# A two-layer hybrid trunk: layer 1's q, k, v from raw x with the norm applied afterwards, a buffer of their own for the merged tokens' high halves, and output products amid the cross-attention's softmax

## The edit

Layer 1's q, k and v are computed from x times the norm's weight, without the root mean square; the sums of squares for the norm run inside q, ahead of its last two chunks. The reciprocal root is multiplied into the cosine and sine tables for q and k, and, turned by two transposes, into v as it is evacuated; u and all later products use the normed tokens as before. The loads of the gating tensors move behind v in layer 1. The merged tokens' high halves get a buffer of their own, so that the first two of four are cut before the last branch products, and the split of `br21` stands in its usual place. The cross-attention's second query evacuation goes to VectorE, the first piece of `xq1` is split earlier, and the first half of the output's chunks is multiplied around the transposes of the last two heads' probabilities. All but the first item is done in both layers.

```diff
...
             + [("wo", 4), ("xtok", 4), ("xq", 2), ("xs", 2), ("xq", 2, 2), ("xpt", 2), ("xs", 2, 2), ("xpv", 2),
-               ("xpt", 2, 2), ("xpv", 2, 2), ("xo", 3), ("htok", 2), ("xo", 1, 3), ("htok", 2, 2), ("router", 1)])
+               ("xo", 2), ("xpt", 2, 2), ("xpv", 2, 2), ("xo", 1, 2), ("htok", 2), ("xo", 1, 3), ("htok", 2, 2), ("router", 1)])
+LATER_JOBS = [("q", 2), ("norm0", 1), ("k", 1), ("rtok", 1)] + MIX_JOBS[2:]
...
+        raw_hi = over("raw_hi", arena_at, 6536, KC, T)
+        raw_lo = over("raw_lo", arena_at, 8584, KC, T)
+        mix_rstd_tok = small[:, 84:86]
...
+        merged_hi = over("merged_hi", arena_at, 8584, KC, T)
...
-        xn_hi = over("xn_hi", arena_at, 8576, KC, T)
...
+                            gating_loads(0)
+                    if name == "cx" and layer:
+                        sp.wait_ge(S["acc_ready"], JOB[layer, "v", 0][1])
                         gating_loads(layer)
...
                     split_to(layer, "q", 0)
-                    x_norm(layer, "norm0", True)
+                    for i in range(4):
+                        act.wait_ge(S["x_ready"], 4 * n_x[0] + i + 1)
+                        for k in (2 * i, 2 * i + 1):
+                            link(act.activation(raw_hi[:, k, :], xT[:, k, :], ACT.Copy, scale=vec[:, layer, ROW_MIX + k:ROW_MIX + k + 1]))
+                        act.sem_inc(S["raw_high"], 1)
+                    x_squares()
+                    x_root(layer, "norm0")
+                    split_to(layer, "kv", 0, ahead=1)
                 for i in range(2):
                     split_to(layer, "q", i)
                     evac(layer, "q", i, qraw[:, 2 * i:2 * i + 2, :], "qraw_ready")
+                if layer:
+                    x_high()
                 split_to(layer, "kv", 0)
                 evac(layer, "k", 0, kraw[:, 0, :], "qraw_ready", view=lambda a: a[:, 0:T])
-                evac(layer, "v", 0, vtok[:, 0:2, :], "v_ready", view=lambda a: a.rearrange("p (t c) -> p t c", t=2)[:, :, P:])
+                if layer:
+                    acc = job_wait(act, layer, "rtok")
+                    link(act.copy(mix_rstd_tok, acc[:, 0:2 * P].rearrange("p (t q) -> p t q", t=TB)[:, :, 0]))
+                    act.sem_inc(free(layer, "rtok"), 1)
+                    acc = job_wait(act, layer, "v").rearrange("p (t c) -> p t c", t=2)
+                    for tb in range(TB):
+                        link(act.activation(vtok[:, tb, :], acc[:, tb, P:], ACT.Copy, scale=mix_rstd_tok[:, tb:tb + 1]))
+                    act.sem_inc(free(layer, "v"), 1)
+                    act.sem_inc(S["v_ready"], 1)
+                else:
+                    evac(layer, "v", 0, vtok[:, 0:2, :], "v_ready", view=lambda a: a.rearrange("p (t c) -> p t c", t=2)[:, :, P:])
...
+                def merged_high(i):
+
+                    act.wait_ge(S["merged_full"], 4 * layer + i + 1)
+                    post(act.copy(merged_hi[:, 2 * i:2 * i + 2, :], merged[:, 2 * i:2 * i + 2, :]), "merged_high")
...
+                        if (i, h) == (1, 1):
+                            act.wait_ge(S["acc_ready"], JOB[layer, "br01", 1][1])
+                            merged_high(0)
+                            merged_high(1)
                         for j in range(2) if (i, h) != (2, 1) else ():
                             split_to(layer, f"br{i}{h}", j)
 
-                act.wait_ge(S["acc_ready"], JOB[layer, "gate21", 1][1])
-                for i in range(4):
-                    if i == 2:
-                        split_to(layer, "br21", 0)
-                        split_to(layer, "br21", 1)
-                    act.wait_ge(S["merged_full"], 4 * layer + i + 1)
-                    post(act.copy(h_hi[:, 2 * i:2 * i + 2, :], merged[:, 2 * i:2 * i + 2, :]), "merged_high")
+                split_to(layer, "br21", 0)
+                split_to(layer, "br21", 1)
+                merged_high(2)
+                merged_high(3)
                 act.wait_ge(S["acc_ready"], JOB[layer, "br21", 1][1])
-                act.wait_ge(S["merged_high"], 4 * layer + 4)
...
                     for k in (2 * i, 2 * i + 1):
-                        link(act.activation(xn_hi[:, k, :], xT[:, k, :], ACT.Copy, scale=vec[:, layer, ROW_XN + k:ROW_XN + k + 1]))
+                        link(act.activation(h_hi[:, k, :], xT[:, k, :], ACT.Copy, scale=vec[:, layer, ROW_XN + k:ROW_XN + k + 1]))
                     act.sem_inc(S["h_high"], 1)
                 n_x[0] += 1
+                split_to(layer, "xq1", 0, ahead=0)
...
-                    evac(layer, "xq", i, qxT[:, 2 * i:2 * i + 2, :], "qx_ready")
                     if i == 1:
                         split_to(layer, "xq0", 1)
+                    else:
+                        evac(layer, "xq", i, qxT[:, 2 * i:2 * i + 2, :], "qx_ready")
...
-            def norm(col, layer, split_low, invert=True):
...
-                    if i == 2 and not invert:
-                        split_to(0, "xv1", 0, ahead=0)
+                    if i == 2 and between:
+                        split_to(layer, *between, ahead=0)
...
-                norm(ROW_MIX, layer, True, layer > 0)
+                if layer:
+                    split_to(layer, "kv", 0, ahead=0)
+                norm(ROW_MIX, layer, True, layer > 0, ("u" if layer else "xv1", 0))
                 if layer == 0:
                     split_to(0, "xv1", 1, ahead=0)
+                else:
+                    link(dve.tensor_tensor(cosT[:, :], cosT[:, :], rstd, ALU.mult))
+                    link(dve.tensor_tensor(sinT[:, :], sinT[:, :], rstd, ALU.mult))
...
-                    post(dve.tensor_tensor(merged_lo[:, part, :], merged[:, part, :], h_hi[:, part, :].bitcast(F32),
+                    post(dve.tensor_tensor(merged_lo[:, part, :], merged[:, part, :], merged_hi[:, part, :].bitcast(F32),
                                            ALU.subtract), "merged_ready")
 
                 for h in range(2):
                     for i in range(3):
+                        if (i, h) == (2, 1):
+                            merged_part(0)
+                            merged_part(1)
                         for j in range(2):
                             split_to(layer, f"gate{i}{h}", j)
                         for j in range(2):
-                            if (i, h) != (2, 1):
-                                split_to(layer, f"br{i}{h}", j)
-                            elif j == 0:
-                                merged_part(0)
-                                merged_part(1)
-                            else:
-                                split_to(layer, "br21", 0)
+                            split_to(layer, f"br{i}{h}", j)
                             acc = job_wait(dve, layer, f"br{i}{h}", j)
                             dve.wait_ge(S["sig_ready"], n + 1)
                             c0 = 4 * h + 2 * j
...
                             if i == 2:
                                 dve.sem_inc(S["merged_full"], 1)
                             n += 1
-                split_to(layer, "br21", 1)
...
                         link(dve.scalar_tensor_tensor(h_lo[:, k, :], xT[:, k, :], vec[:, layer, ROW_XN + k:ROW_XN + k + 1],
-                                                      xn_hi[:, k, :].bitcast(F32), ALU.mult, ALU.subtract))
+                                                      h_hi[:, k, :].bitcast(F32), ALU.mult, ALU.subtract))
...
                 for i in range(4):
...
                         x_low(i - 1)
                     add_x(layer, "wo", i)
                 x_low(3)
+                split_to(layer, "xq1", 0, ahead=0)
...
-                split_to(layer, "xq0", 0)
+                acc = job_wait(dve, layer, "xq", 1)
+                post(dve.tensor_copy(qxT[:, 2:4, :], two(acc)), "qx_second")
+                dve.sem_inc(free(layer, "xq", 1), 1)
                 split_to(layer, "xq0", 1)
...
                 scale(2)
+                o_part(0)
                 scale(3)
-                for i in range(4):
+                for i in range(1, 4):
                     o_part(i)
...
+                def raw_low(i):
+
+                    dve.wait_ge(S["raw_high"], i + 1)
+                    for k in (2 * i, 2 * i + 1):
+                        link(dve.scalar_tensor_tensor(raw_lo[:, k, :], xT[:, k, :], vec[:, layer + 1, ROW_MIX + k:ROW_MIX + k + 1],
+                                                      raw_hi[:, k, :].bitcast(F32), ALU.mult, ALU.subtract))
+                    dve.sem_inc(S["raw_ready"], 1)
+
                 if layer + 1 < L:
                     split_to(layer + 1, "q", 0, ahead=0)
-                for i in range(4):
-                    add_x(layer, "moe", i)
-                    if i:
-                        pair_sums(i - 1)
-                pair_sums(3)
-                if layer + 1 < L:
+                    add_x(layer, "moe", 0)
+                    add_x(layer, "moe", 1)
+                    raw_low(0)
+                    add_x(layer, "moe", 2)
```

(114 more changed lines are left out.)

## What the kernel has to compute

```python
def rms_norm(x, g):
    xf = x.astype(jnp.float32)
    y = xf * lax.rsqrt(jnp.mean(xf * xf, axis=-1, keepdims=True) + EPS)
    return (y * g.astype(jnp.float32)).astype(x.dtype)
...
def memory_cross_attention(h, m, w_q, w_kv, w_o):
    ...
    s = jnp.einsum('bshd,bmhd->bhsm', q, k).astype(jnp.float32) * (X_HEAD_DIM ** -0.5)
    p = jax.nn.softmax(s, axis=-1).astype(v.dtype)
    o = jnp.einsum('bhsm,bmhd->bshd', p, v).reshape(bsz, seq, D_MODEL)
    return o @ w_o
...
    for l in range(DEPTH):
        h = rms_norm(x, mix_norm[l])
        q, k, v, u, vg, cx, cb, cc, gl = split_columns(h @ w_in[l])
        q = apply_rope(q.reshape(bsz, seq, A_HEADS, A_HEAD_DIM), positions)
        k = apply_rope(k.reshape(bsz, seq, A_KV_HEADS, A_HEAD_DIM), positions)
...
        merged = (gates[:, :, 0] * (y_a @ w_branch[l, 0])
                  + gates[:, :, 1] * (y_b @ w_branch[l, 1])
                  + gates[:, :, 2] * (y_c @ w_branch[l, 2]))
        x = x + merged @ w_out[l]
        x = x + memory_cross_attention(rms_norm(x, xattn_norm[l]), rms_norm(mem, mem_norm[l]),
                                       w_xq[l], w_xkv[l], w_xo[l])
        x = x + hierarchical_moe(rms_norm(x, ffn_norm[l]), w_router_group[l], b_router_group[l],
                                 w_router_expert[l], b_router_expert[l],
                                 w_expert_in[l], w_expert_out[l])
    return rms_norm(x, final_norm)
```

## Baseline

| | us |
|---|---|
| time, median of 3 runs (lowest, highest) | 1674.19 (1673.24, 1674.54) |
| the profiled execution's own time | 1668.83 |
| its span | 1667.0 |
| TensorE busy in the span | 1324.9 (79%) |
| VectorE busy | 587.1 (35%) |
| ScalarE busy | 448.4 (27%) |

### Its profile

One profiled execution on the slowest core, in us unless ns is written; L12 is line 12 of the kernel. 1 busy time (PEld: TensorE's weight loads), 2 busy tenths in 40 slices (PEclk: granted clock), 3 DMA queues, 4 the chain that ended last, 5 costly groups with the idle time before them and its releaser, 6 DMA issues.

```text
span 1667.0 us, 30744 instructions
## 1 busy us (share of the span) xinstructions
PE 1324.9 (79%) x13385; PEld 1020.6 (61%) x13385; DVE 587.1 (35%) x916; ACT 448.4 (27%) x648; POOL 0.4 (0%) x5
## 2 busy tenths in 40 slices
PE   6999999998677675767677999998987655666665
PEld 5999999985354352535347999997944323433332
DVE  6658746544121201102016785565421100110102
ACT  6454444532120111011014445445310000101001
POOL 0000000000000000000000000000000000000000
PEclk8999999999889798988867999998999987987886
DMA  9843458349999999999997326672699999999993
GB/s 346 297 167 115 152 179 334 131 155 392 417 426 422 427 427 423 426 423 427 427 390 262 122 94 211 247 260 101 239 384 428 427 427 427 426 427 425 427 428 157
DMA packets 94021, 534.19 MB, mean 320 GB/s; under 512 B 10018, under 2 KB 14522, under 8 KB 67900
## 3 DMA queue, kind: packets, MB, share of 16 engines
q1 hardware_dynamic: 90900, 522.24, 78.0%
q10 hardware_dynamic: 2984, 9.91, 1.5%
HBM read 525.84 MB, written 6.29 MB: 319 GB/s over the span
## 4 chain that ended last, share of the span: by engine, by line
PE 51%; DMA 39%; DVE 6%; issue 2%; ACT 2%; SPq 0%; DVEq 0%; ACTq 0%
DMA ring<-in_w_expert_out 32%; PE banks L1541 28%; DMA ring<-in_w_expert_in 6%; PE banks L1568 6%; PE banks L1918 5%; PE banks L1874 4%; PE banks L1929 2%; PE banks L1891 1%; DVE stat L1402 1%; PE banks L1738 1%; DVE w_lo L954 1%; PE banks L1754 1%; PE banks L1676 0%; DVE arena L1397 0%; DVE xT L1097 0%
## 5 line engine op out<-in xcount | busy, mean ns | idle before, releaser
L1874 PE MATMUL banks<-ring,arena 128*32 128x256 f32 x3968 | 286.1, 439 | 152.0 <-DMA ring<-in_w_expert_in 145.4
L1874 PEld LDWEIGHTS banks<-ring,arena 128*32 128x32 f32 x3968 | 133.6, 123 | 284.9 <-DMA ring<-in_w_expert_in 179.2
L954 DVE TENSOR_TENSOR w_lo<-ring,w_hi 128x2048 fp32r<-128x2048 f32 (+1 forms) x105 | 215.1, 2049 | 133.9 <-ACTq L575 122.0
L1541 PE MATMUL banks<-h_hi,w_hi 128*128 128x256 f32 x784 | 223.3, 285 | 0.1
L1541 PE MATMUL banks<-h_hi,w_lo 128*128 128x256 f32 x784 | 221.8, 283 | 0.0
L1395 DVE TENSOR_TENSOR arena<-arena,banks 128x128 f32<-128x128 f32 x65 | 18.8, 289 | 564.7 <-ACT arena L909 564.7
L1918 PE MATMUL banks<-ring,arena 128*32 128x256 f32 x2016 | 147.7, 442 | 79.7 <-DMA ring<-in_w_expert_out 67.6
L909 ACT ACTIVATE arena<-banks 128x128 f32<-128x128 f32 x65 | 18.1, 278 | 697.1 <-PE banks L1874 697.1
L1541 PE MATMUL banks<-h_lo,w_hi 128*128 128x256 f32 x720 | 203.7, 283 | 0.0
L598 ACT CAST w_hi<-ring 128x2048 fp32r<-128x2048 f32 (+1 forms) x105 | 179.9, 1714 | 82.8 <-PE banks L1541 34.2
L1918 PEld LDWEIGHTS banks<-ring,arena 128*32 128x32 f32 x2016 | 72.5, 124 | 136.3 <-issue 49.7
(11 more groups left out here) (346 smaller groups left out, 2101.4 us busy)
## 6 DMA issues: line engine op xcount, KB each, us to landing
ring<-in_w_expert_in SPq DMA_DIRECT2D x124, 2048.0 KB, 23.7
ring<-in_w_expert_out SPq DMA_DIRECT2D x63, 2048.0 KB, 24.7
ring<-in_w_in SPq DMA_DIRECT2D x24, 2048.0 KB, 8.9
ring<-in_w_branch SPq DMA_DIRECT2D x12, 1024.0 KB, 5.0
ring<-in_w_out SPq DMA_DIRECT2D x4, 2048.0 KB, 7.9
ring<-in_w_xq SPq DMA_DIRECT2D x4, 2048.0 KB, 10.7
spare_unit<-in_w_expert_in SPq DMA_DIRECT2D x4, 2048.0 KB, 12.8
ring<-in_w_xo SPq DMA_DIRECT2D x4, 2048.0 KB, 7.9
```

The source lines that it names most:

```text
L954: post(dve.tensor_tensor(piece_view(w_lo, *key), piece_view(ring, *key), high_view(*key).bitcast(F32), ALU.subtract), "w_split")
L1541: ins = pe.matmul(acc, stationary(a, k), moving(b, k), start=k == 0 and n == 0, stop=k == kc - 1 and n == 2)
L1874: ins = pe.matmul(G[32 * j:32 * j + 32, :], xTe[:, k, e * SL:(e + 1) * SL], w[:, k % 4, :, j * P:(j + 1) * P], start=k == 0, stop=k == KC - 1,
```

## Timing with the edit

Faster: a run takes 1.3% less time than it did.

| | before | after |
|---|---|---|
| time, median (lowest, highest), us | 1673.72 (1668.02, 1674.54) | 1648.84 (1648.03, 1650.37) |
| profiled execution's own time, us | 1668.83 | 1648.03 |
| its span, us | 1667.0 | 1646.2 |

The kernel is faster: ratio 0.987, 95% interval 0.9854 to 0.9887, about 22 us of 1674 (19 to 24 by the interval). The medians of the table, four runs each, are 24.9 us apart; against the 1670.95 us of the 19 runs of before that stand with the experiments it is 22.1 us, and the two profiled executions are 20.8 us apart.

The account below looks back on a forecast made before the run. The prediction took TensorE as the bound where the change acts and transfers as the expert stage's; 5 us at the border plus 9 over both layers made 14, shaded to 13: 1661 us, between 1654 and 1669.

Parts of the forecast that it names:

- the price of a wait: Dense part of each layer: a TensorE wait that goes away moves everything behind it forward, the expert stage by as much.
- a danger behind new gaps: At the new places: gaps, with TensorE's clock low behind them, cost more than is won; 1680 us, slower at 0.05.
- shaded to 13: Whole kernel: the sum of 14 us less was lowered to 13, as new waits can appear.
- Dense time carries through to the end: From the dense part into the expert stage: transfer-bound expert work starts earlier by as much as TensorE's wait shrinks.
- The border: Between the last expert product and layer 1's q: 10 us sooner, less sums, transposes and new waits, 5 us net.
- The start of q: Layer 1: q needs only two added chunks, a cast and a subtraction; start at 879.5 instead of 889.7, 10 us.
- What is given back: Inside layer 1's q: 4 us of sums, about 1 us for two transposes, and waits where q outruns the additions.
- The merged tokens: Around the merged tokens: 3.4 us of TensorE waits in layer 0 mostly go with an own buffer, 2.5 us.
- late weight piece: At each of the new places: ScalarE and VectorE, in one order each, deliver a weight piece late; 1680 us, slower at 0.05.
- The cross-attention: At its scores and transposes: TensorE waits of 2.4 and 1.7 us shrink by perhaps 2 us.
- Layer 1 was taken to be like layer 0: Merged tokens and cross-attention: 4.5 us per layer, 9 in all if both layers are alike.

## Looking back

### Why the prediction was wrong: the waits were priced, the slow products behind them were not

The forecast was 1661 us, within 1654 to 1669, and the kernel takes 1648.84: the direction was right, and the size too small. The main cause of the gain is that TensorE's waits at three places shrank (the border between the layers, the merged tokens, and the cross-attention's scores and transposes), and that most products which had run at the lower clock behind such waits now run at the full one. In the traces the two layers' dense stages and the border between them are 21.5 us shorter together, and TensorE is 10.2 us less busy with nearly the same products. That idleness slows what comes behind it is shown at one place, the cross-attention's scores: with four products put into the wait ahead of them, the wait kept, they took 3.72 us instead of 5.24 and 5.38, and the kernel was 0.16% faster (0.02 to 0.31). At the other places it is read from the granted clock of the traces.

The step that failed is the price of a wait: the forecast took each wait's own row and left the products behind it at their old length. It named the low clock only as a danger behind new gaps, not as something that removing old gaps gives back.

The account by the starts of marked products in the traces (us): the warm-up products behind the router, the last expert product, the rotary embedding's first product, and the same two again in layer 1:

| kernel | layer 0 dense done | last expert product | rotary, layer 1 | layer 1 dense done | last expert product |
|---|---|---|---|---|---|
| before | 374.30 | 875.30 | 923.34 | 1195.90 | 1647.54 |
| after | 368.60 | 868.48 | 909.21 | 1173.27 | 1626.78 |
| only q, k, v from raw x | 374.02 | 873.21 | 914.93 | 1185.98 | 1640.07 |
| only the merged tokens' buffer and the cross-attention's parts | 368.78 | 869.30 | 918.40 | 1182.66 | 1636.72 |
| before, wait ahead of the scores filled | 373.33 | 874.58 | 922.21 | 1191.88 | 1645.91 |
| after, query's parts undone | 372.07 | 872.71 | 913.34 | 1178.50 | 1631.43 |

So layer 0's dense stage gives 5.7 us, the border 7.3 (48.0 to 40.7), and layer 1's dense stage 8.5 (272.6 to 264.1), 21.5 in all. The forecast had 4.5, 5 and 4.5, 14 in all, shaded to 13. Without q, k, v from raw x, the other parts brought 0.76% (0.51 to 1.0) of the whole change's 1.3.

- **Dense time carries through to the end.** This was the premise and it held. The first expert stage, between the warm-up products and the last expert product, was 1.1 us shorter after. The second one varies with no cause that the traces name: it took 451.6 us in the trace before and 452.9 to 454.1 in the five others. The trace before happened to have the shortest, which is why the profiled executions are 20.8 us apart and layer 1's dense stage ends 22.6 us earlier.
- **The border was forecast at 5 us and gave 7.3; with raw x alone the border became 6.3 us shorter and the kernel 0.4% faster (0.26 to 0.54).** The start of q, which no longer waits for the norm, was right (9.8 us sooner, forecast 10). What is given back was mis-sized: the eight products that sum the squares, now inside q, were priced at 4 us, by the 2.07 us of their second half. That row came from a stretch with a granted clock of 0.50; amid q the eight products take 1.89 us. The two added transposes were priced at 1 us and take 0.4, and one wait of 0.7 us came ahead of u. A wait of 4.3 us is left ahead of q, and q's first products still run at 0.56.
- **The merged tokens were forecast at 2.5 us and gave 1.2 in layer 0** (the first query product starts at 296.87 instead of 298.07) and 1.0 in layer 1 (from the rotary embedding's first product to that product 192.3 us instead of 193.3). This term, two waits taken away by cutting the merged tokens' high halves earlier, was too large. The wait of 2.3 us went, but one of 1.5 us came ahead of the last gate. ScalarE now casts two merged chunks (1.35 us) before the gate's weight piece, whose split on VectorE ends that much later. That is the late weight piece that the forecast named as its danger, seen at this place in both layers; here are the three operations and the wait in layer 0 of the trace after:

```profile
249.15 1.35 ACT L807 CAST merged_hi<-arena 128x512 fp32r<-128x512 f32 x2 [0.24 <-ACT arena L819]
250.67 1.91 ACT L609 CAST w_hi<-ring 128x2048 fp32r<-128x2048 f32 x1 [0.17 <-ACT merged_hi L807]
...
252.66 2.29 DVE L990 TENSOR_TENSOR w_lo<-ring,w_hi 128x2048 fp32r<-128x2048 f32 x1 [6.92 <-ACTq L586]
...
255.06 0.39 PE L1599 MATMUL banks<-h_hi,w_hi 128*128 128x256 f32 x1 [1.52 <-DVEq L981]
```

- **The cross-attention was forecast at 2 us per layer and gave 4.5 in layer 0:** 1.3 by the shorter wait ahead of the scores (2.44 to 1.12), 1.6 by the scores themselves (5.24 to 3.69), and 1.6 is left for the stretch where output products now stand amid the last transposes; no run had these alone. The forecast read the wait's row, 2.4 us, and took the products behind it as fixed. With only the query's parts undone, layer 0 fell back to a wait of 2.16 us and scores of 5.38, layer 1 to a wait of 2.15 with its scores at 3.69, and the kernel lost 3.8 us by the medians.
- **Layer 1 was taken to be like layer 0, and gave 8.5 us instead of 5.7.** The largest piece is not in the waits: the last values products took 6.49 us at a granted clock of 0.55 before, behind three waits of about 1 us, and took 3.72 in layer 0 and 3.62 in both layers of the kernel after. Here are their window and their row before, and the same products in the kernel with raw x alone and in the one with the scores' wait filled, where nothing was changed at this place:

```profile
1161.36:1167.60 6.24, 6.24 (x17) 5.05 (x17) 0.82 (x2) 0.59 (x1) 0.00 (x0) 0.55 0.01 3
```

```profile
1161.36 6.49 PE L1754 MATMUL banks<-arena 128*128 128x256 f32 x16 [0.98 <-ACTq L836]
```

```profile
1154.21 3.72 PE L1821 MATMUL banks<-arena 128*128 128x256 f32 x16 [0.98 <-ACTq L864]
```

```profile
1158.42 5.41 PE L1759 MATMUL banks<-arena 128*128 128x256 f32 x16 [0.98 <-ACTq L836]
```

So 2.8 us of layer 1's gain could come, or come in part, without the output products, and may be luck of the one trace of before; how often the clock falls there is not known. With output products there, TensorE has no such row of waits, and the clock stayed at 1.00 in both layers.

Taken together, what the clock gave back is 1.6 and 1.7 us at the two scores, 2.8 at layer 1's values, and 2.6 at the sums (4.47 busy us to 1.89): 8.7 us. An estimate from half-microsecond windows of the two traces comes near it. It takes the missing share of the clock times TensorE's busy time, from 50 us to the end of layer 1's dense stage, without the expert stage between: 1.6 us lost in layer 0, 4.3 at the border and 6.2 in layer 1 before; 0, 1.5 and 0 after. That is 10.6 us less, of which 1.6, at layer 1's merged tokens, cost no time before, as the slow products only used up the next wait (1.1 us in layer 0, none in layer 1). The forecast missed 7.5 us of the 21.5, and had the merged tokens 2.8 too high over both layers, so 10.3 were missing elsewhere; the clock is the greater part of these.

The Trainium skill, page "TensorE: Matmul & The Clock Gate", section "Why this matters for your kernels", advises against idle gaps between bursts of matmuls because the clock drops behind them. Behind the 4.3 us left ahead of q the trace agrees, with 0.56. The page speaks of gaps longer than the waits at the scores; there the traces show the drop too, 0.69 behind 2.44 us, but 1.00 behind 1.12. What they add is that it isn't certain: with the query's parts undone, one wait of 2.16 us had a clock of 0.66 behind it and one of 2.15 us had 1.00.

Not settled: what decides whether the clock falls behind a wait of that length. The merged tokens' wait of 2.27 or 2.28 us, with the same program around it, stands six times in the traces of before, of raw x alone and of the filled wait; the clock fell behind it twice. Here are the 4 us from its end on in before, layer 0 and layer 1:

```profile
273.50:277.50 4.00, 3.10 (x24) 2.92 (x24) 3.46 (x3) 0.62 (x1) 0.00 (x0) 1.00 1.05 401
1092.10:1096.10 4.00, 3.93 (x21) 3.96 (x22) 3.49 (x3) 0.62 (x1) 0.00 (x0) 0.60 1.06 403
```

No run varied what decides it. Nor did one have the merged tokens' buffer, the second evacuation or the output products each alone.

### What to carry to other kernels

Read the granted clock of the stretch behind each wait of TensorE, not only the wait's row: where it is under 1.00, the products there can shrink too when the wait does, and their rows are no price for the same products elsewhere. One trace shows whether the clock fell there in that execution, not whether it does so each time. If a wait can't be removed, harmless products in it can pay: with four identity products in a wait of 2.1 to 2.4 us, in two layers, the kernel was 0.16% faster (0.02 to 0.31). And when a cast is moved forward on an engine with one fixed order, look for the weight piece that now comes behind it: here it took back 1.5 us per layer.

### What was not expected of the hardware

Two waits of TensorE of 2.16 and 2.15 us, before the same 16 products in the two layers of one kernel, had granted clocks of 0.66 and 1.00 behind them; and the first fell only later, when the products, which start at 313.15 us, had run for more than 0.8 us:

```profile
313.50:314.00 0.50, 0.50 (x4) 0.45 (x3) 0.48 (x1) 0.50 (x1) 0.00 (x0) 1.00 0.85 360
314.50:315.00 0.50, 0.50 (x2) 0.41 (x2) 0.00 (x0) 0.50 (x1) 0.00 (x0) 0.50 1.07 459
```

Three waits of 0.91, 1.10 and 0.98 us with a few transposes between them had 0.55 behind them once; the same sequence with a first wait of 0.56 us, in the kernel with raw x alone, had the values at a clock of 1.00, 3.72 us. In the kernel with the scores' wait filled, the mean clock was 0.56 from 165 to 167 us, although the profile has TensorE busy in all of that stretch and of the five microseconds before it.
